# A mixture kernel's gate-weight table built in two halves, one of them in the middle of the group before

## The chip, the cores and the metric

The kernel runs on 8 cores of one Trainium2 chip, one program per core without communication. The metric is the device time of the slowest core in microseconds (us).

## The reference, cut to what matters

One decoder layer: attention in two head groups, then PEER, a retrieval over 128 x 128 single-neuron experts. The change acts in PEER alone.

```python
D_MODEL = 1024; PEER_HEADS = 8; PEER_N_KEYS = 128; PEER_TOPK = 16
def chunk(xc):                       # tokens (after RMSNorm)
    q = (xc @ w_query).reshape(PEER_CHUNK, PEER_HEADS, 2, PEER_SUBKEY_DIM)
    s = jnp.einsum('chpd,hpnd->chpn', q, sub_keys).astype(jnp.float32)
    s1, i1 = lax.top_k(s[:, :, 0], PEER_TOPK)
    s2, i2 = lax.top_k(s[:, :, 1], PEER_TOPK)
    ...                              # best 16 of the 256 sums: e1, e2 (keys), best
    experts = e1 * PEER_N_KEYS + e2
    g = jax.nn.softmax(best, axis=-1)
    act = jax.nn.gelu(jnp.einsum('cd,chkd->chk', xc, u[experts]), approximate=False)
    return jnp.einsum('chk,chkd->cd', (g * act).astype(v.dtype), v[experts])
h = h + chunk(rms_norm(h))
```

## The kernel before

Each core owns 33 blocks of 128 tokens. In the last stage it takes them in eleven groups of three blocks (384 tokens). It does not gather experts: it computes all 16,384 hidden values of every token, in 128 chunks of 128 experts, and multiplies them by a dense table of gate weights that is zero outside the chosen experts. For each token the table is the product of two one-hot masks of VectorE (128 columns each, one of them scaled by the gates), summed over the 128 choices by one matmul; four tokens share a PSUM buffer, which ScalarE casts and transposes into `Wg` in SBUF. Then each chunk takes eight matmuls (`h_mm`), a Gelu on ScalarE, a product with its row of `Wg` on VectorE, and six matmuls into the accumulators (`v_mm`), which run two chunks behind. Build and `h_mm` use the same two PSUM buffers `BK`, and three blocks of accumulators take the other six banks. All operations are recorded first and then sorted, engine by engine, by a list scheduler that uses estimated durations; the dependencies are those of the order in which the program records them.

Of the kernel before, what the change touches and what calls it, by code (L numbers as in the profile page):

```python
# [9 lines left out]
BF16 = mybir.dt.bfloat16  # L10
U32 = mybir.dt.uint32
AF = mybir.ActivationFunctionType
ALU = mybir.AluOpType
# [268 lines left out]
def build(NOWN, debug=False, phases="ABC", skip_c2=False):  # L282
# [8 lines left out]
    def dsc(name, shape, dt):  # L291
        return nc.dram_tensor(name, list(shape), dt, kind=skind)
# [13 lines left out]
    UB = dsc("UB", [32, 128, 8, 512], BF16)  # L306
    VB = dsc("VB", [32, 128, 4, 1024], BF16)
    XT = dsc("XT", [NOWN, 128, 8, 128], BF16)
    dUB, dVB = ([Buf() for _ in range(32)] for _ in range(2))
# [24 lines left out]
    with ExitStack() as ges:  # L334
# [3 lines left out]
        def sb(es, shape, dt=F32):  # L338
            ncnt[0] += 1
            return Tile(es.enter_context(nc.sbuf_tensor(f"t{ncnt[0]}", list(shape), dt)))  # L340

        def ps(es, shape, dt=F32):
            ncnt[0] += 1
            per_bank = 512 if dt == F32 else 1024
            n = int(np.prod(shape[1:]))
            nb_ = -(-n // per_bank)
            t = es.enter_context(nc.psum_tensor(f"p{ncnt[0]}", [128, nb_ * per_bank], dt))
            v = t[:, 0:n]
            if len(shape) == 3:
                v = v.rearrange("p (a b) -> p a b", a=shape[1])  # L350
            return Tile(v)
# [6 lines left out]
        def nel(ap):  # L358
            n = 1
            for s_ in ap.shape[1:]:  # L360
                n *= int(s_)
            return n

        def act(fn, r, w, dur=0.3):
            S.op("act", fn, r, w, dur)
# [4 lines left out]
        def pe(fn, r, w, dur=0.15):  # L370
            S.op("pe", fn, r, w, dur)

        def A(out, in_, func, r, w, **kw):
            act(lambda e: e.activation(out=out, in_=in_, func=func, **kw), r, w, 0.25 + nel(out) * 0.00075)  # L374

        def TT(out, in0, in1, op, r, w, eng="dve"):
            S.op(eng, lambda e: e.tensor_tensor(out=out, in0=in0, in1=in1, op=op), r, w, 0.12 + nel(out) * 0.0016)  # L377

        def TS(out, in0, s1, s2, op0, op1, r, w, eng="dve"):
            if op1 is None:  # L380
                S.op(eng, lambda e: e.tensor_scalar(out=out, in0=in0, scalar1=s1, scalar2=None, op0=op0), r, w,  # L381
                     0.12 + nel(out) * 0.001)
            else:
                S.op(eng, lambda e: e.tensor_scalar(out=out, in0=in0, scalar1=s1, scalar2=s2, op0=op0, op1=op1), r, w,  # L384
                     0.12 + nel(out) * 0.001)
# [12 lines left out]
        def CP(eng, out, in_, r, w):  # L398
            if eng == "act":
                act(lambda e: e.copy(out=out, in_=in_), r, w, 0.25 + nel(out) * 0.00075)  # L400
            else:
                S.op(eng, lambda e: e.tensor_copy(out=out, in_=in_), r, w,  # L402
                     (0.12 + nel(out) * 0.00105) if eng == "dve" else (0.3 + nel(out) * 0.0006))

        def MM(out, lhsT, rhs, start, stop, r, w):
            pe(lambda e: e.matmul(out, lhsT, rhs, start=start, stop=stop), r, w, 0.1 + nel(rhs) * 0.00052)  # L406
# [4 lines left out]
        def DMA(eng, out, in_, r, w):  # L411
            S.dma(eng, lambda e: e.dma_start(out=out, in_=in_), r, w, 2.5 + nel(out) * 128 * 4 / 1.0e5)  # L412
# [235 lines left out]
        for es in phase("B"):  # L648
# [68 lines left out]
            for i in range(NOWN):  # L717
# [7 lines left out]
                for kb in range(0, last + 1):  # L725
# [11 lines left out]
                    t = kb - 2 * i  # L737
# [101 lines left out]
        for es in phase("C"):  # L839
          T = NOWN * 128  # L840
          E1T = sb(es, [128, T], BF16)
          E2T = sb(es, [128, T], BF16)
          GGT = sb(es, [128, T], BF16)
          iotaf = sb(es, [128, 128])
          S.op("pool", lambda e: e.iota(iotaf.t[:, :], pattern=[[1, 128]], base=0, channel_multiplier=0,  # L845
                                        allow_small_or_imprecise_dtypes=True), [], [iotaf])
          with ExitStack() as es1:
            es_outer = es
            es = es1
# [132 lines left out]
            es = es_outer  # L982
          S.defer = True
          GB = 3
          NGRP = 0 if skip_c2 else -(-NOWN // GB)
          Wg = sb(es, [128, 128, GB * 128], BF16)
          xg = sb(es, [128, 8, GB * 128], BF16)
          hg = [sb(es, [128, D]) for _ in range(GB)]
          ust = [sb(es, [128, 8, 512], BF16) for _ in range(2)]
          vst = [sb(es, [128, 4, 1024], BF16) for _ in range(2)]  # L990
          gl = [sb(es, [128, GB * 128], BF16) for _ in range(3)]
          wa = [sb(es, [128, GB * 128], BF16) for _ in range(3)]
          At = [sb(es, [128, 128], BF16) for _ in range(4)]
          Bt = [sb(es, [128, 128], BF16) for _ in range(4)]
          yo = sb(es, [128, D])
          ACC = [ps(es, [128, D]) for _ in range(GB)]
          BK = [ps(es, [128, 512]) for _ in range(2)]
          ldn = [0]
          for grp in range(NGRP):
              blks = list(range(grp * GB, min(NOWN, (grp + 1) * GB)))  # L1000
              nb_ = len(blks)
              G = nb_ * 128
              for j, bi in enumerate(blks):
                  DMA("sp", xg.t[:, :, j * 128:(j + 1) * 128], XT[bi], [dXT[bi]], [xg])
                  DMA("sp", hg[j].t[:, :], H2[bi], [dH2[bi]], [hg[j]])
              for t0 in range(0, G, 4):
                  bk = BK[(t0 // 4) % 2]
                  bkv = bk.t[:, :].rearrange("p (a b) -> p a b", a=4)
                  for tt in range(4):
                      tg = grp * GB * 128 + t0 + tt  # L1010
                      a_, b_ = At[(t0 + tt) % 4], Bt[(t0 + tt) % 4]
                      TS(a_.t[:, :], iotaf.t[:, :], E1T.t[:, tg:tg + 1], GGT.t[:, tg:tg + 1], ALU.is_equal, ALU.mult,
                         [iotaf, E1T, GGT], [a_])
                      TS(b_.t[:, :], iotaf.t[:, :], E2T.t[:, tg:tg + 1], None, ALU.is_equal, None, [iotaf, E2T], [b_])
                      MM(bkv[:, tt, :], b_.t[:, :], a_.t[:, :], True, True, [a_, b_], [bk])
                  CP("act", Wg.t[:, :, t0:t0 + 4].rearrange("p n t -> p t n"), bkv, [bk], [Wg])
              def load_w(gq):
                  DMA("sp", ust[gq % 2].t[:, :, :], UB[gq], [dUB[gq]], [ust[gq % 2]])
                  DMA("pool", vst[gq % 2].t[:, :, :], VB[gq], [dVB[gq]], [vst[gq % 2]])

              def h_mm(c):
                  gq, cc = divmod(c, 4)
                  k_ = gq % 2
                  bk = BK[c % 2]
                  for kc in range(8):
                      MM(bk.t[:, 0:G], ust[k_].t[:, kc, cc * 128:(cc + 1) * 128], xg.t[:, kc, 0:G], kc == 0, kc == 7,
                         [ust[k_], xg], [bk])
                  A(gl[c % 3].t[:, 0:G], bk.t[:, 0:G], AF.Gelu, [bk], [gl[c % 3]])
                  TT(wa[c % 3].t[:, 0:G], gl[c % 3].t[:, 0:G], Wg.t[:, c, 0:G], ALU.mult, [gl[c % 3], Wg], [wa[c % 3]])
                  return k_  # L1030

              def v_mm(c, k_):
                  cc = c % 4
                  for j in range(nb_):
                      for half in range(2):
                          MM(ACC[j].t[:, half * 512:(half + 1) * 512], wa[c % 3].t[:, j * 128:(j + 1) * 128],
                             vst[k_].t[:, cc, half * 512:(half + 1) * 512], c == 0, c == 127, [wa[c % 3], vst[k_]], [ACC[j]])

              load_w(0)
              load_w(1)  # L1040
              pendv = []
              for c in range(128):
                  k_ = h_mm(c)
                  pendv.append((c, k_))
                  if len(pendv) > 2:
                      v_mm(*pendv.pop(0))
                  if c % 4 == 1 and c > 4 and c // 4 + 1 < 32:
                      load_w(c // 4 + 1)
              while pendv:
                  v_mm(*pendv.pop(0))  # L1050
              for j, bi in enumerate(blks):
                  TT(yo.t[:, :], ACC[j].t[:, :], hg[j].t[:, :], ALU.add, [ACC[j], hg[j]], [yo])
                  DMA("sp", y[bi], yo.t[:, :], [yo], [])
# [109 lines left out]
```

How the kernel before makes its waits and increments, by code:

```python
    def _run(self, lst, eng):  # L246
        for w, fn, s, inc in lst:
            for sw, v in w:
                eng.wait_ge(self.sems[sw], v)
            if fn is not None:
                fn(eng).then_inc(self.sems[s], inc)
```

## Time and profile before

| | |
|---|---|
| time, median of 3 runs | 14874.56 us (14867.5 to 14944.38) |
| profiled execution | 15049.77 us |
| span of its slowest core (core 3) | 15048.0 us |
| TensorE matmuls busy | 8907.2 us (59%) |
| VectorE busy | 5788.0 us (38%) |
| ScalarE busy | 6724.6 us (45%) |
| mean granted TensorE clock, core 3 | 0.744 |

The span runs from the first to the last instruction of the slowest core; busy shares are averages over stages with different limits. The stage that the change touches takes up the last two fifths of the span. Instructions carry the line of the helper that records them: L406 is a matmul, L400 a copy on ScalarE, L381 and L384 the two forms of the mask operation on VectorE, L374 an activation, L377 a product of two tensors.

### The profile page before, as it was taken

How to read it: one execution, taken by the hardware profiler on the slowest of the kernel's cores; microseconds unless marked ns; L12 is line 12 of the kernel's file. 1: busy time of each engine (PE TensorE's matmuls, PEld its weight loads, DVE VectorE, ACT ScalarE, POOL GpSimd, SP SyncE). 2: the span in 40 equal slices, each digit the busy share in tenths (PEclk: the TensorE clock that was granted, in tenths of full speed). 3: DMA queues.
4: the chain of work that ended last, by engine and by line, in shares of the span. 5: the costliest groups of instructions: out<-in, count | busy, mean ns of one | idle time of the engine just before them, and what ended most of it. 6: DMA issues, size and time to landing. Idle time of an engine off the chain costs nothing. (4 is left out here: it accounts for less than half of the span.)

```text
span 15048.0 us, 240616 instructions; the slowest of 8 cores (14814.2 to 15048.0 us)
## 1 busy us (share of the span) xinstructions
PE 8907.2 (59%) x72628; PEld 5448.6 (36%) x72628; DVE 5788.0 (38%) x19383; ACT 6724.6 (45%) x9498; POOL 634.7 (4%) x702
## 2 busy tenths in 40 slices
PE   4555456777777776111111185966957758659659
PEld 2222234555555554111111142433424324324334
DVE  4555510000000001777777725244153352452451
ACT  4444424456676776000000436255264463562662
POOL 0000022210000000000000000000000000000000
PEclk7666567579999998555555576867868769769779
DMA  3222189987777776000000032422424324225224
GB/s 90 64 65 61 48 265 295 296 266 220 219 229 223 232 233 207 10 11 11 11 10 4 18 126 78 176 82 109 160 74 147 115 84 181 104 87 190 89 102 172
DMA packets 461954, 1942.85 MB, mean 129 GB/s; under 512 B 91872, under 2 KB 129504, under 8 KB 360224
## 3 DMA queue, kind: packets, MB, share of 16 engines
q1 hardware_dynamic: 367008, 1357.01, 26.9%
q0 software_dynamic: 93696, 570.46, 11.6%
q8 instruction: 628, 10.29, 0.3%
q14 instruction: 622, 5.10, 0.1%
HBM read 1762.65 MB, written 164.63 MB: 128 GB/s over the span
## 5 line engine op out<-in xcount | busy, mean ns | idle before, releaser
L406 PE MATMUL p<-t 128*128 128x129 bf16 (+8 forms) x69922 | 8598.8, 278 | 4998.4 <-ACT t L400 1886.0
L406 PEld LDWEIGHTS p<-t 128*128 128x128 bf16 (+2 forms) x69922 | 5197.7, 104 | 8321.3 <-issue 6260.2
L374 ACT ACTIVATE t<-p 128x512 bf16<-128x512 f32 (+1 forms) x5896 | 3062.7, 573 | 4427.6 <-PE p L406 4417.4
L400 ACT CAST t<-p 128x512 bf16<-128x512 f32 (+2 forms) x1188 | 2630.6, 2214 | 2173.9 <-PE p L406 2081.7
L377 DVE TENSOR_TENSOR t<-t 128x384 bf16<-128x384 bf16 (+10 forms) x3159 | 1665.0, 528 | 3701.8 <-PE p L406 3263.7
L384 DVE TENSOR_SCALAR t<-t 128x128 bf16<-128x128 f32 x4224 | 1445.8, 342 | 627.2 <-PE p L406 620.4
L803 DVE RECIPROCAL t<-p 128x4 f32<-128x4 f32 x66 | 12.1, 183 | 3353.3 <-PE p L406 3353.3
L381 DVE TENSOR_SCALAR t<-t 128x128 bf16<-128x128 f32 (+2 forms) x4306 | 1207.9, 281 | 27.4 <-DMA t<-biasd 8.1
L409 PE MATMUL p<-t 128*128 128x128 bf16 (+1 forms) x2706 | 343.3, 289 | 1125.0 <-DVE t L377 890.2
L400 ACT COPY t<-p 128x1024 bf16<-128x1024 bf16 (+8 forms) x792 | 580.3, 737 | 712.6 <-PE p L409 381.5
L374 ACT ACTIVATE t<-t 128x8 f32<-128x8 f32 (+6 forms) x1255 | 430.9, 349 | 909.3 <-DVE t L396 396.7
L409 PEld LDWEIGHTS p<-t 128*128 128x128 bf16 (+1 forms) x2706 | 254.7, 144 | 1260.3 <-issue 1244.6
L402 POOL CAST t<-t 128x512 bf16<-128x512 f32 (+4 forms) x177 | 354.4, 2003 | 4270.4 <-PE p L409 2024.9
L412 POOL DMA_DIRECT2D t<-VB x352 | 186.1, 529 | 6774.4 <-PE p L406 6336.6
L389 DVE SCALAR_TENSOR_TENSOR t<-t 128x1024 bf16<-128x1024 f32 (+4 forms) x297 | 253.2, 853 | 548.4 <-ACT t L400 267.0
L396 DVE TENSOR_REDUCE t<-t 128x8 f32<-128x512 f32 (+4 forms) x363 | 398.2, 1097 | 35.3 <-ACT t L374 4.0
L377 DVE TENSOR_TENSOR t<-p,t 128x256 bf16<-128x256 f32 (+4 forms) x264 | 164.8, 624 | 310.0 <-PE p L406 286.5
L402 DVE CAST t<-p 128x512 bf16<-128x512 f32 (+1 forms) x99 | 86.2, 871 | 401.0 <-ACT t L400 388.6
L934 DVE FIND_INDEX8 t<-t 128x8 uint32<-128x128 f32 x528 | 138.5, 287 | 0.0
L931 DVE FIND_INDEX8 t<-t 128x8 uint32<-128x128 f32 x528 | 138.5, 286 | 0.0
L925 DVE MATCH_REPLACE8 t<-t 128x128 f32<-128x128 f32 x528 | 138.2, 276 | 0.0
L845 POOL IOTA t<- 128x128 f32 x1 | 0.2, 238 | 2713.9 <-POOLq L256 2713.9
(39 smaller groups left out, 1158.0 us busy)
## 6 DMA issues: line engine op xcount, KB each, us to landing
t<-KV SPq DMA_DIRECT2D x1122, 643.0 KB, 5.2
t<-VB POOLq DMA_DIRECT2D x352, 1024.0 KB, 6.4
t<-UB SPq DMA_DIRECT2D x352, 1024.0 KB, 6.8
t<-peer_uT POOLq DMA_DIRECT2D x32, 2048.0 KB, 25.6
t<-peer_v POOLq DMA_DIRECT2D x32, 2048.0 KB, 36.5
t<-hseq SPq DMA_DIRECT2D x66, 512.0 KB, 4.1
t<-hown SPq DMA_DIRECT2D x66, 512.0 KB, 4.3
t<-H SPq DMA_DIRECT2D x66, 512.0 KB, 3.9
```

Source lines behind the costliest of these rows:

```text
L374: act(lambda e: e.activation(out=out, in_=in_, func=func, **kw), r, w, 0.25 + nel(out) * 0.00075)
L377: S.op(eng, lambda e: e.tensor_tensor(out=out, in0=in0, in1=in1, op=op), r, w, 0.12 + nel(out) * 0.0016)
L381: S.op(eng, lambda e: e.tensor_scalar(out=out, in0=in0, scalar1=s1, scalar2=None, op0=op0), r, w, 0.12 + nel(out) * 0.001)
L384: S.op(eng, lambda e: e.tensor_scalar(out=out, in0=in0, scalar1=s1, scalar2=s2, op0=op0, op1=op1), r, w, 0.12 + nel(out) * 0.001)
L389: dve(lambda e: e.scalar_tensor_tensor(out=out, in0=in0, scalar=sc, in1=in1, op0=op0, op1=op1), r, w, 0.12 + nel(out) * 0.0016)
L396: dve(lambda e: e.tensor_reduce(out=out, in_=in_, axis=AX.X, op=ALU.add), r, w, 0.12 + nel(in_) * 0.00105)
L400: act(lambda e: e.copy(out=out, in_=in_), r, w, 0.25 + nel(out) * 0.00075)
L402: S.op(eng, lambda e: e.tensor_copy(out=out, in_=in_), r, w, (0.12 + nel(out) * 0.00105) if eng == "dve" else (0.3 + nel(out) * 0.0006))
L406: pe(lambda e: e.matmul(out, lhsT, rhs, start=start, stop=stop), r, w, 0.1 + nel(rhs) * 0.00052)
L409: pe(lambda e: e.transpose(out, in_, ident), r, w, 0.2)
L412: S.dma(eng, lambda e: e.dma_start(out=out, in_=in_), r, w, 2.5 + nel(out) * 128 * 4 / 1.0e5)
L931: dve(lambda e, h=h, p=p: e.max_index(out=ix.t[:, h, p, 0:8], in_max=t16.t[:, h, p, 0:8], in_values=sc.t[:, 2 * h + p, :]), [sc, t16s[h][p ...
```

## The change

`Wg` becomes two tiles of 64 keys, `WH[0]` and `WH[1]`. `build_half` builds one of them: per token a mask of 64 columns and one of 128, eight tokens to a PSUM buffer. A group's first half is recorded before chunk 64 of the group before it, its second half at the start of its own group. The mask buffers go from four pairs to eight, and the rotation of `BK` is counted across builds and chunks.

```diff
@@ -983,53 +983,70 @@
           S.defer = True
           GB = 3
           NGRP = 0 if skip_c2 else -(-NOWN // GB)
-          Wg = sb(es, [128, 128, GB * 128], BF16)
+          WH = [sb(es, [128, 64, GB * 128], BF16) for _ in range(2)]
           xg = sb(es, [128, 8, GB * 128], BF16)
           hg = [sb(es, [128, D]) for _ in range(GB)]
           ust = [sb(es, [128, 8, 512], BF16) for _ in range(2)]
           vst = [sb(es, [128, 4, 1024], BF16) for _ in range(2)]
           gl = [sb(es, [128, GB * 128], BF16) for _ in range(3)]
           wa = [sb(es, [128, GB * 128], BF16) for _ in range(3)]
-          At = [sb(es, [128, 128], BF16) for _ in range(4)]
-          Bt = [sb(es, [128, 128], BF16) for _ in range(4)]
+          At = [sb(es, [128, 64], BF16) for _ in range(8)]
+          Bt = [sb(es, [128, 128], BF16) for _ in range(8)]
           yo = sb(es, [128, D])
           ACC = [ps(es, [128, D]) for _ in range(GB)]
           BK = [ps(es, [128, 512]) for _ in range(2)]
-          ldn = [0]
-          for grp in range(NGRP):
-              blks = list(range(grp * GB, min(NOWN, (grp + 1) * GB)))
+          bkn = [0]
+          abn = [0]
+
+          def grp_blocks(grp):
+              return list(range(grp * GB, min(NOWN, (grp + 1) * GB)))
+
+          def build_half(grp, hv):
+              G = len(grp_blocks(grp)) * 128
+              for t0 in range(0, G, 8):
+                  bk = BK[bkn[0] % 2]
+                  bkn[0] += 1
+                  bkv = bk.t[:, :].rearrange("p (a b) -> p a b", a=8)
+                  for tt in range(8):
+                      tg = grp * GB * 128 + t0 + tt
+                      a_, b_ = At[abn[0] % 8], Bt[abn[0] % 8]
+                      abn[0] += 1
+                      TS(a_.t[:, :], iotaf.t[:, 64 * hv:64 * hv + 64], E1T.t[:, tg:tg + 1], GGT.t[:, tg:tg + 1],
+                         ALU.is_equal, ALU.mult, [iotaf, E1T, GGT], [a_])
+                      TS(b_.t[:, :], iotaf.t[:, :], E2T.t[:, tg:tg + 1], None, ALU.is_equal, None, [iotaf, E2T], [b_])
+                      MM(bkv[:, tt, :], b_.t[:, :], a_.t[:, :], True, True, [a_, b_], [bk])
+                  CP("act", WH[hv].t[:, :, t0:t0 + 8].rearrange("p n t -> p t n"), bkv, [bk], [WH[hv]])
+
+          def load_w(gq):
+              DMA("sp", ust[gq % 2].t[:, :, :], UB[gq], [dUB[gq]], [ust[gq % 2]])
+              DMA("pool", vst[gq % 2].t[:, :, :], VB[gq], [dVB[gq]], [vst[gq % 2]])
+
+          NGRP_ = NGRP
+          if NGRP_ > 0:
+              build_half(0, 0)
+          for grp in range(NGRP_):
+              blks = grp_blocks(grp)
               nb_ = len(blks)
               G = nb_ * 128
               for j, bi in enumerate(blks):
                   DMA("sp", xg.t[:, :, j * 128:(j + 1) * 128], XT[bi], [dXT[bi]], [xg])
                   DMA("sp", hg[j].t[:, :], H2[bi], [dH2[bi]], [hg[j]])
-              for t0 in range(0, G, 4):
-                  bk = BK[(t0 // 4) % 2]
-                  bkv = bk.t[:, :].rearrange("p (a b) -> p a b", a=4)
-                  for tt in range(4):
-                      tg = grp * GB * 128 + t0 + tt
-                      a_, b_ = At[(t0 + tt) % 4], Bt[(t0 + tt) % 4]
-                      TS(a_.t[:, :], iotaf.t[:, :], E1T.t[:, tg:tg + 1], GGT.t[:, tg:tg + 1], ALU.is_equal, ALU.mult,
-                         [iotaf, E1T, GGT], [a_])
-                      TS(b_.t[:, :], iotaf.t[:, :], E2T.t[:, tg:tg + 1], None, ALU.is_equal, None, [iotaf, E2T], [b_])
-                      MM(bkv[:, tt, :], b_.t[:, :], a_.t[:, :], True, True, [a_, b_], [bk])
-                  CP("act", Wg.t[:, :, t0:t0 + 4].rearrange("p n t -> p t n"), bkv, [bk], [Wg])
-              def load_w(gq):
-                  DMA("sp", ust[gq % 2].t[:, :, :], UB[gq], [dUB[gq]], [ust[gq % 2]])
-                  DMA("pool", vst[gq % 2].t[:, :, :], VB[gq], [dVB[gq]], [vst[gq % 2]])
-
-              def h_mm(c):
+              build_half(grp, 1)
+
+              def h_mm(c, G=G):
                   gq, cc = divmod(c, 4)
                   k_ = gq % 2
-                  bk = BK[c % 2]
+                  bk = BK[bkn[0] % 2]
+                  bkn[0] += 1
                   for kc in range(8):
                       MM(bk.t[:, 0:G], ust[k_].t[:, kc, cc * 128:(cc + 1) * 128], xg.t[:, kc, 0:G], kc == 0, kc == 7,
                          [ust[k_], xg], [bk])
                   A(gl[c % 3].t[:, 0:G], bk.t[:, 0:G], AF.Gelu, [bk], [gl[c % 3]])
-                  TT(wa[c % 3].t[:, 0:G], gl[c % 3].t[:, 0:G], Wg.t[:, c, 0:G], ALU.mult, [gl[c % 3], Wg], [wa[c % 3]])
+                  TT(wa[c % 3].t[:, 0:G], gl[c % 3].t[:, 0:G], WH[c // 64].t[:, c % 64, 0:G], ALU.mult,
+                     [gl[c % 3], WH[c // 64]], [wa[c % 3]])
                   return k_
 
-              def v_mm(c, k_):
+              def v_mm(c, k_, nb_=nb_):
                   cc = c % 4
                   for j in range(nb_):
                       for half in range(2):
@@ -1040,6 +1057,8 @@
               load_w(1)
               pendv = []
               for c in range(128):
+                  if c == 64 and grp + 1 < NGRP_:
+                      build_half(grp + 1, 0)
                   k_ = h_mm(c)
                   pendv.append((c, k_))
                   if len(pendv) > 2:
```

## Rows read from the trace of the kernel before

**Rows 1.** Costliest groups of instructions, 9780 to 9900 us (inside a build), core 3.

```profile
line engine op names shapes xcount | busy us, mean ns | idle before us <-releasers
L400 ACT CAST t<-p 128x512 bf16<-128x512 f32 x49 | 119.3, 2434 | 4.3
L384 DVE TENSOR_SCALAR t<-t 128x128 bf16<-128x128 f32 x190 | 65.0, 342 | 29.3 <-PE p L406 29.2
...
```

**Rows 2.** Timeline of VectorE in that build: start us, duration us, instruction.

```profile
9850.24 0.34 DVE L384 TENSOR_SCALAR t<-t 128x128 bf16<-128x128 f32 x1
9850.50 0.28 DVE L381 TENSOR_SCALAR t<-t 128x128 bf16<-128x128 f32 x1
9850.69 0.34 DVE L384 TENSOR_SCALAR t<-t 128x128 bf16<-128x128 f32 x1
...
```

**Rows 3.** Stretches of compute, core 3: busy us by engine, granted clock, DMA.

```profile
core 3: us, PE busy (x) PEld busy (x) DVE busy (x) ACT busy (x) POOL busy (x), PEclk, DMA share, GB/s
9400.00:9425.00 25.00, 25.00 (x138) 13.40 (x137) 3.58 (x10) 4.90 (x10) 1.15 (x3) 1.00 0.53 208
...
9475.00:9500.00 25.00, 25.00 (x113) 12.07 (x112) 2.87 (x8) 3.72 (x9) 1.06 (x2) 0.81 0.47 169
...
```

## The prediction

> In the stage that the change touches, build and compute alternate. The build is bound by ScalarE: its evictions run back to back at 2.43 us for four tokens, with 4.3 us of idle time in 49 of them, while VectorE waits 29 us for the matmuls [rows 1]. In compute TensorE is busy without a gap [rows 3].
>
> The change keeps the number of evictions, 96 in a group, and their 512 elements, since each takes eight tokens of half the keys. But both halves need the one-hot of the second key, so VectorE makes 768 masks of 128 columns and 768 of 64 in a group, in place of 384 and 384. A pair of masks now takes 0.45 us from start to start, 0.26 for the weighted one and 0.19 for the other [rows 2]. If the 64 columns save about a quarter of the first, a pair is an estimated 0.39 us and eight are 3.1 us, more than the eviction beside them: VectorE becomes the bound of the build. That is (3.1 - 2.5) x 96 = 58 us a group, 640 us in eleven groups.
>
> Nor does much come to lie beside compute. The build and the first-layer matmuls take turns on the same two PSUM buffers in program order, so the matmuls of chunk 64 wait until 47 of the 48 rounds in front of them are evicted, and only two chunks of second-layer matmuls are left to fill that time. The second break costs a few us more in each group, say 60 us in all. The granted clock falls from 1.00 to 0.81 within compute [rows 3]; two shorter stretches may shift that either way, by some 100 us.
>
> The strongest way to the other side: the engines' queues do slip the first half of the build under the compute. That would hide 48 x 2.5 = 120 us in ten groups, less some 300 us of added masks in the other half: about 14,000 us.
>
> I predict 15,560 us, with 15,280 to 15,950 as the range; chances 0.07 faster, 0.03 within 0.5%, 0.90 slower.

## Result and profile after

The changed kernel takes 15847.43 us (median of 10 runs, 15756.72 to 15924.02), beside 14934.57 us for the kernel before in 10 runs (14867.5 to 15039.74). The ratio is 1.0605, with a 95% interval of 1.0568 to 1.0643: slower by 6%. Some runs of these kernels fall into a slower state: ratios with an interval compare the other runs alone, while the medians of the experiments below are over all their runs.

| | before | after |
|---|---|---|
| profiled execution | 15049.77 us | 15777.69 us |
| span of its slowest core | 15048.0 us (core 3) | 15776.1 us (core 6) |
| span of core 6 | 14818.3 us | 15776.1 us |
| VectorE busy | 5788.0 us | 7331.5 us |
| ScalarE busy | 6724.6 us | 6724.9 us |

First the page of the kernel after: its two largest groups of masks and the group of evictions (line, engine, operation, output and input, count, then busy us and mean ns, then the idle time before them and what ended it).

```profile
L400 ACT CAST t<-p 128x512 bf16<-128x512 f32 (+2 forms) x1188 | 2631.4, 2215 | 3102.6 <-PE p L406 3102.5
...
L384 DVE TENSOR_SCALAR t<-t 128x64 bf16<-128x64 f32 x8448 | 2587.2, 306 | 13.5 <-PE p L406 9.9
L381 DVE TENSOR_SCALAR t<-t 128x128 bf16<-128x128 f32 (+1 forms) x8530 | 2371.4, 278 | 29.5 <-DMA t<-biasd 14.5
...
```

The same three groups on the page of the kernel before:

```profile
L400 ACT CAST t<-p 128x512 bf16<-128x512 f32 (+2 forms) x1188 | 2630.6, 2214 | 2173.9 <-PE p L406 2081.7
...
L384 DVE TENSOR_SCALAR t<-t 128x128 bf16<-128x128 f32 x4224 | 1445.8, 342 | 627.2 <-PE p L406 620.4
...
L381 DVE TENSOR_SCALAR t<-t 128x128 bf16<-128x128 f32 (+2 forms) x4306 | 1207.9, 281 | 27.4 <-DMA t<-biasd 8.1
...
```

The evictions are as many and as long as before; the masks are twice as many. A narrow mask lasts 306 ns, where the wide one lasted 342 [rows 1]: half the columns save a tenth of the duration.

The same groups inside one build (9700 to 9800 us, core 6), which answer to [rows 1]:

```profile
L400 ACT CAST t<-p 128x512 bf16<-128x512 f32 x30 | 73.1, 2435 | 27.5 <-PE p L406 27.5
L384 DVE TENSOR_SCALAR t<-t 128x64 bf16<-128x64 f32 x239 | 72.1, 302 | 0.0
L381 DVE TENSOR_SCALAR t<-t 128x128 bf16<-128x128 f32 x240 | 65.6, 274 | 0.0
L406 PE MATMUL p<-t 128*128 128x64 bf16 x240 | 50.8, 211 | 49.8 <-DVE t L381 37.4 <-DVE t L384 9.4
...
```

The roles have changed over. Before, ScalarE idled 4.3 us in 49 evictions and VectorE waited 29 us for TensorE; now VectorE never waits, and ScalarE idles 27.5 us in 30 evictions, waiting for matmuls that wait for masks. Thirty rounds in 100 us make 3.3 us a round.

The timeline of that build (start us, duration us, instruction) shows the pace, beside [rows 2]:

```profile
9700.01 0.31 DVE L384 TENSOR_SCALAR t<-t 128x64 bf16<-128x64 f32 x1
...
9700.23 0.28 DVE L381 TENSOR_SCALAR t<-t 128x128 bf16<-128x128 f32 x1
...
9700.42 0.31 DVE L384 TENSOR_SCALAR t<-t 128x64 bf16<-128x64 f32 x1
...
9700.59 2.43 ACT L400 CAST t<-p 128x512 bf16<-128x512 f32 x1 [0.92 <-PE p L406]
...
9703.94 2.43 ACT L400 CAST t<-p 128x512 bf16<-128x512 f32 x1 [0.92 <-PE p L406]
...
```

A pair of masks takes 0.41 to 0.42 us from start to start (the first here from 9700.01 to 9700.42), and the eviction starts every 3.35 us. It still lasts 2.43 us, and waits 0.92 us for the next round.

One more table, of stretches of the kernel after (us, busy time by engine, granted clock, DMA), beside [rows 3]: the last of a compute stretch, the one where the next half of a build begins, and two of that half.

```profile
core 6: us, PE busy (x) PEld busy (x) DVE busy (x) ACT busy (x) POOL busy (x), PEclk, DMA share, GB/s
...
9625.00:9650.00 25.00, 24.89 (x135) 13.32 (x136) 3.58 (x10) 4.90 (x10) 1.59 (x3) 1.00 0.48 179
9650.00:9675.00 25.00, 20.73 (x113) 9.81 (x113) 13.69 (x62) 11.00 (x9) 1.11 (x2) 0.95 0.53 201
9675.00:9700.00 25.00, 12.67 (x60) 6.22 (x60) 25.00 (x120) 18.25 (x8) 0.00 (x0) 0.50 0.01 2
9700.00:9725.00 25.00, 12.55 (x61) 6.20 (x60) 25.00 (x121) 17.98 (x8) 0.00 (x0) 0.50 0.00 1
...
```

The half in the middle of the group stands alone: in its stretches TensorE has some 60 matmuls in 25 us, all for masks, and hardly any data moves (1 or 2 GB/s), while VectorE is busy all the time. Apart from its first and last few microseconds nothing of it lies beside compute.

Summed over the stage, a build being counted from the start of its first eviction to the end of its last, core 6 spends 2681 us in builds before and 3583 us after (+902); between them and behind the last one it spends 3682 us and 3672 us. So all the time that the stage lost is in the builds. Core 6's span grew by 958 us; the 66 us that this leaves lie ahead of the first build, in the stages that the change does not touch.

### The profile page after: what moved, and what is told of

Read it like the earlier page. It is cut to its first block and busy times, and to the rows that moved or that the text cites. A ratio compares the mean times of both kernels' runs of the same rounds, so it can differ in the third digit from the quotient of the medians.

```text
span 15776.1 us, 273434 instructions; the slowest of 8 cores (15709.4 to 15776.1 us)
## 1 busy us (share of the span) xinstructions
PE 9741.4 (62%) x76379; PEld 5824.8 (37%) x76852; DVE 7331.5 (46%) x27831; ACT 6724.9 (43%) x9498; POOL 635.9 (4%) x702
## 5 line engine op out<-in xcount | busy, mean ns | idle before, releaser
L406 PE MATMUL p<-t 128*128 128x384 bf16 (+9 forms) x73673 | 9430.7, 268 | 4885.4 <-DVE t L396 1685.5
L406 PEld LDWEIGHTS p<-t 128*128 128x128 bf16 (+2 forms) x74146 | 5574.0, 103 | 8667.4 <-issue 6528.1
L377 DVE TENSOR_TENSOR t<-t 128x384 bf16<-128x384 bf16 (+10 forms) x3159 | 1673.4, 531 | 3482.9 <-PE p L406 2996.2
L384 DVE TENSOR_SCALAR t<-t 128x64 bf16<-128x64 f32 x8448 | 2587.2, 306 | 13.5 <-PE p L406 9.9
L381 DVE TENSOR_SCALAR t<-t 128x128 bf16<-128x128 f32 (+1 forms) x8530 | 2371.4, 278 | 29.5 <-DMA t<-biasd 14.5
L377 DVE TENSOR_TENSOR t<-p,t 128x256 bf16<-128x256 f32 (+4 forms) x264 | 164.7, 624 | 310.9 <-PE p L406 281.3
```

## Experiments

**Both halves at the start of their group** (the break taken back, all else kept).

```diff
-          if NGRP_ > 0:
-              build_half(0, 0)
...
+              build_half(grp, 0)
               build_half(grp, 1)
...
-                  if c == 64 and grp + 1 < NGRP_:
-                      build_half(grp + 1, 0)
```

> Both halves are built at the start of their own group, one behind the other; the masks, the eight tokens to a buffer and the rotation of the buffers stay as changed. Theory: VectorE's masks set the round (eight pairs of 0.42 us), so a group's build stays at about 321 us, as in the first group of the changed kernel, which has both halves in one stretch, and the time at about 15,800 us: 1.055 to 1.06 of the kernel before. Rival: the break in the middle of the group is what costs (draining, refilling, the clock); then the time falls back to within 1% of the kernel before, under 15,100 us.

Measured: 15894.87 us, ratio 1.0572 (1.0467 to 1.0676). The builds sum to 3578 us on core 6, beside 3583 us with the break; evictions start every 3.35 us (median) in both. The break costs next to nothing, and where a half that is recorded in one piece stands does not matter.

**The second mask left out.** The second-key mask is made for the first eight tokens only.

```diff
-                      TS(b_.t[:, :], iotaf.t[:, :], E2T.t[:, tg:tg + 1], None, ALU.is_equal, ...)
+                      if abn[0] <= 8:
+                          TS(b_.t[:, :], iotaf.t[:, :], E2T.t[:, tg:tg + 1], None, ALU.is_equal, ...)
```

> The changed kernel, with the masks of the second key made for the first eight tokens only and used for all tokens: that part of the computation is left out, while every matmul, eviction and the break in the middle of the group stay. VectorE then has eight masks of 64 columns in a round, 8 x 0.22 = 1.8 us, as much as in the kernel before. Theory: the round falls to ScalarE's eviction, 2.45 to 2.55 us, the build of a group from 326 to about 250 us, the time to about 15,000 us (1.00 to 1.01 of the kernel before). Rival: the round of eight matmuls, their hand-over to ScalarE or the break is what costs; then rounds stay above 3 us and the time above 15,500 us.

Measured: 14985.98 us (four runs, 14821.38 to 15159.07), beside 15024.89 us (seven runs, 14899.19 to 15151.08) for the kernel before, run beside it. The loss is gone. The groups of 9000 to 9500 us, core 6:

```profile
L400 ACT CAST t<-p 128x512 bf16<-128x512 f32 x77 | 187.4, 2434 | 14.5 <-PE p L406 8.0
...
L384 DVE TENSOR_SCALAR t<-t 128x64 bf16<-128x64 f32 x624 | 146.9, 308 | 44.2 <-PE p L406 43.6
...
```

ScalarE is the bound again and VectorE waits for TensorE. The builds sum to 2678 us, what they took before the change. The halves, the rounds of eight matmuls and the break are all still there, so none of them carries the loss.

**The kernel before with the masks of the changed one.** One table, four tokens to a buffer, the build at the start. The second copy of the wide mask is made and waited for, but not used.

```diff
-                      TS(a_.t[:, :], iotaf.t[:, :], E1T..., GGT..., ALU.is_equal, ALU.mult, ..., [a_])
-                      TS(b_.t[:, :], iotaf.t[:, :], E2T..., None, ALU.is_equal, None, ..., [b_])
-                      MM(bkv[:, tt, :], b_.t[:, :], a_.t[:, :], True, True, [a_, b_], [bk])
+                      ah, b2 = Ah[(t0 + tt) % 4], B2[(t0 + tt) % 4]
+                      for v, bb in ((0, b_), (1, b2)):
+                          TS(ah[v].t, iotaf.t[:, 64 * v:64 * v + 64], E1T..., GGT..., ..., [ah[v]])
+                          TS(bb.t[:, :], iotaf.t[:, :], E2T..., None, ALU.is_equal, None, ..., [bb])
+                      MM(bkv[:, tt, :], b_.t[:, :], a_.t[:, :], True, True, [ah[0], ah[1], b_, b2], [bk])
```

> The kernel before, with one table, four tokens to a buffer and the whole build at the start of the group, but with the masks of the changed kernel: the weighted mask in two pieces of 64 columns, and the mask of the second key made twice (the second copy is only waited for). Theory: four tokens take 8 x 0.42 = 3.35 us on VectorE, more than the 2.43 us eviction, so the build grows from 243 to about 321 us a group and the time to about 15,800 us (1.055 to 1.06). Rival: what costs is in the split of the table, the rounds of eight matmuls or the break, not in the masks; then the time stays within 1% of the kernel before, under 15,100 us.

Measured: 15856.29 us, beside 15024.89 us, ratio 1.0604 (1.0498 to 1.071). The groups of 9000 to 9500 us, core 6:

```profile
L400 ACT CAST t<-p 128x512 bf16<-128x512 f32 x96 | 233.9, 2436 | 97.1 <-PE p L406 91.1 <-DVE t L377 6.0
L384 DVE TENSOR_SCALAR t<-t 128x64 bf16<-128x64 f32 x768 | 229.6, 299 | 0.5 <-PE p L406 0.5
L381 DVE TENSOR_SCALAR t<-t 128x128 bf16<-128x128 f32 x768 | 207.8, 271 | 0.0
...
```

The masks alone, put into the old kernel, bring the whole loss: ScalarE idles 97.1 us in 96 evictions, VectorE 0.5 us, and the builds sum to 3584 us.

**A PSUM buffer for each** (the builds in one, the chunks in the other).

```diff
-                  bk = BK[bkn[0] % 2]      # in build_half
-                  bkn[0] += 1
+                  bk = BK[0]
...
-                  bk = BK[bkn[0] % 2]      # in h_mm
-                  bkn[0] += 1
+                  bk = BK[1]
```

> The changed kernel, with one PSUM buffer for the builds alone and the other for the chunks alone, instead of both in turns for both. Theory: it is the common rotation that puts the build and the compute one behind the other; without it the recorded order lets them run beside each other, and although a round can't be shorter than VectorE's 3.35 us and both have a single buffer, a group falls from 657 us to about 470, the time to about 13,800 us (13,200 to 14,600). Rival: the engines are too full, or the order of the queues keeps the build in front; then the build still stands alone, with no matmuls of compute in it, and the time stays at 15,500 us or above.

Measured: 16670.04 us, ratio 1.11 (1.102 to 1.1181). The overlap that was expected did not come. The groups of 9900 to 10040 us, inside a build, core 3:

```profile
L384 DVE TENSOR_SCALAR t<-t 128x64 bf16<-128x64 f32 x292 | 90.3, 309 | 14.4 <-PE p L406 14.4
L400 ACT CAST t<-p 128x512 bf16<-128x512 f32 x37 | 90.0, 2434 | 52.7 <-PE p L406 52.7
L381 DVE TENSOR_SCALAR t<-t 128x128 bf16<-128x128 f32 x291 | 81.5, 280 | 0.3
L406 PE MATMUL p<-t 128*128 128x64 bf16 x288 | 40.2, 212 | 98.6 <-DVE t L381 84.8 <-ACT t L400 10.9 <-DVE t L384 2.7
...
```

In 140 us VectorE makes 583 masks and not one of the chunks' products (L377). Two lines of the timeline, ScalarE and VectorE, show a chunk that waits:

```profile
9889.47 0.82 ACT L374 ACTIVATE t<-p 128x384 bf16<-128x384 f32 x1
...
10048.42 0.89 DVE L377 TENSOR_TENSOR t<-t 128x384 bf16<-128x384 bf16 x3
```

Three Gelus run as the build begins, the third at 9889.47 us, and fill the three Gelu buffers. Their products follow only at 10048.42 us, some 160 us later, when nearly all the masks of the build are made. By the program, the list scheduler gives a free engine the ready operation that was recorded first; with masks recorded 48 rounds ahead, VectorE almost always has one ready (it waits 14.4 us in these 140). With a single buffer each, both kinds of work also became slower: evictions start every 3.83 us (median), and core 6 spends 4082 us between and behind the builds.

**One round before each chunk.** All work and the common rotation of the changed kernel, another order of recording.

```diff
...
-              build_half(grp, 1)
...
-                  if c == 64 and grp + 1 < NGRP_:
-                      build_half(grp + 1, 0)
+                  if c < 48:
+                      build_half(grp, 1, [8 * c])            # the round of eight tokens from 8 * c on
+                  elif 64 <= c < 112 and grp + 1 < NGRP_:
+                      build_half(grp + 1, 0, [8 * (c - 64)])
```

> The changed kernel with all its masks, matmuls, evictions and its common rotation of the two PSUM buffers; only the order of recording differs: one round of the build is recorded before each chunk, the second half before chunks 0 to 47 of its own group and the next group's first half before chunks 64 to 111, in place of 48 rounds in a row. Theory: build and compute stand one behind the other because 48 rounds are recorded in front of the next chunk, and then VectorE's queue and the buffers serve them first; with one round between two chunks a round and a chunk run side by side in about 4.2 us (bounds: 3.35 us of masks and a 0.36 us product on VectorE; 3.9 us of a round on a single buffer), in place of 3.35 + 2.6 = 5.95 us. That saves about 48 x 1.7 x 2 = 165 us a group and gives about 14,100 us (13,400 to 14,900), with 0.75 the chance of under 15,300. Rival: the engines are too full or hand over too slowly for both, and a pair takes as long as one behind the other; then the time stays at 15,500 us or above.

Measured: 13818.36 us, beside 15061.5 us, ratio 0.9173 (0.9124 to 0.9223). Stretches of core 6 (columns as above) and the groups of 9650 to 9750 us:

```profile
9650.00:9700.00 50.00, 49.14 (x284) 26.90 (x288) 48.35 (x223) 35.87 (x26) 1.58 (x3) 1.00 0.43 147
...
```

```profile
L384 DVE TENSOR_SCALAR t<-t 128x64 bf16<-128x64 f32 x209 | 64.5, 309 | 0.0
L400 ACT CAST t<-p 128x512 bf16<-128x512 f32 x26 | 63.5, 2442 | 28.3 <-PE p L406 28.3
...
L374 ACT ACTIVATE t<-p 128x384 bf16<-128x384 f32 x26 | 21.4, 821 | 0.0
L377 DVE TENSOR_TENSOR t<-t 128x384 bf16<-128x384 bf16 x26 | 9.3, 359 | 3.5 <-ACT t L374 1.6
...
```

Now 26 rounds and 26 chunks share 100 us, 3.8 us for one of each, with TensorE and VectorE both busy almost all the time. The common buffers did not stand in the way, and neither did full engines. But VectorE is busy 48.35 of 50 us and no group of its masks waits for anything, so the doubled masks leave it next to nothing to spare here too.

## Why the prediction was right, and where its terms were off

**The main cause.** The change splits the gate-weight table by first keys, so each half needs the mask of the second key of every token once more: 768 wide masks in a group in place of 384, and 768 narrow ones in place of 384 wide. VectorE, which had waited in the build, became its bound. The eviction on ScalarE kept its 2.43 us, but started every 3.35 us in place of every 2.52. On one core the eleven groups' builds grew from 2681 to 3583 us, and the rest of the stage stayed (3682 and 3672 us); the kernel's time grew from 14934.57 to 15847.43 us. Two runs show that it is the masks. With the second mask left out, and everything else of the change kept, the kernel took 14985.98 us, beside 15024.89 us for the kernel before, and its builds summed to 2678 us. With only the masks of the change put into the old kernel, it took 15856.29 us, and its builds summed to 3584 us.

**VectorE becomes the bound of the build: right, and its term too small.** The prediction took the narrow mask to save a quarter of its 0.26 us, made a round of 3.1 us of it and 640 us in all. The trace has 0.223 us from start to start for 64 columns and 0.257 for 128: a saving of 0.034 us, about an eighth. So a pair costs 0.42 us and a round 3.35 us. Against 2.52 us before, that is 0.83 x 96 = 80 us a group and 880 us in eleven; the builds grew by 902. So this term was some 260 us too small. It had help in landing as near as it did: the 60 us that the forecast put on a second break, and that were not found, made up for part of it. The time still came out 287 us above the forecast of 15,560, and 60 us of these lie in the kernel before, which took 14934.57 us in ten runs and 14874.56 us in the three from which the forecast started. (The forecast's own terms, 14,874.56 + 640 + 60, sum to 15,575.)

The Trainium skill's page "VectorE: DVE Perf Modes" (Mode 2×_2P — use both read ports for one tensor) says that a one-tensor operation on fp32 data in SBUF can take two elements a cycle; with its clock of 0.96 GHz, 64 columns fewer would save an estimated 33 ns. The trace agrees, with 34 ns.

**A second break costs some 60 us: not found.** With both halves built back to back at the start of their group the kernel took 15894.87 us, and its builds summed to 3578 us, beside 3583 us with one half built in the middle of the group before. The break is free to within a microsecond a group.

**The granted clock may shift the time by 100 us either way: small beside the loss, and its cause open.** In the profiled execution of the kernel before, one core's compute ran at 1.00 (2.4 GHz) and in part at 0.81, and the stage outside its builds took 3876 us; on another core, whose compute held 1.00, it took 3682 us. In the profiled execution of the changed kernel both of these cores need 3672 us. So a core that was slowed before got back some 200 us in this one execution, and its builds still lost some 900. That the shorter stretches are the reason is not shown: in another run of the changed kernel one core had a mean clock of 0.730 and took 15997.5 us, while another had 0.742 and took 15767.6 us.

**Nothing comes to lie beside compute: right, but for a reason that was only half of it.** The prediction named the two PSUM buffers that build and chunks use in turns. With a buffer for each, the kernel still did one after the other and took 16670.04 us: in 140 us of such a build VectorE made 583 masks and not one product for the chunks, though three Gelus were done and their products waited some 160 us. With the buffers shared as in the change, and one round of the build recorded before each of 96 chunks in a group instead of 48 rounds in a row, it took 13818.36 us, 0.9173 of the kernel before. So it is the recorded order: 48 rounds in front of the next chunk go first, in VectorE's queue as in the buffers. That the list scheduler prefers what was recorded first is read from the program; the run shows the order that came of it.

**The way to the other side** was that the queues would slip the first half of the build under the compute, for some 14,000 us. This change did not do it, but the work fits beside it: recorded round by round, a round and a chunk together take 3.8 us, where they took 3.35 and 2.6 us one behind the other (333 us for 128 chunks).

## What to carry to other kernels

Before splitting a table or a tile, count what every part must make again, and price it on the engine that has the least slack once the work is doubled, not on the one that is the bound now: an engine at three quarters of a round becomes the bound when its instructions double. A mask of half the width costs far more than half, so take the price from the start-to-start times of two widths. And recording a block of work earlier is no overlap: if dependencies and queues keep the recorded order, the block must be recorded piece by piece between the pieces of the work that it is to run beside.

## What the runs showed of the hardware

- A VectorE mask operation of 128 x 64 starts 0.223 us before the next one, of 128 x 128 0.257 us; with one scalar operand and one operation in place of two of each, 128 x 128 takes 0.196 us. Between these two widths most of the price does not depend on the width.
- An eviction of 128 x 512 from PSUM that writes each element to another row of the table, 768 bytes from the last, takes 2.43 us on ScalarE, whether four tokens of 128 keys or eight of 64 are in the buffer; a plain activation of mostly 128 x 512 elements takes 0.57 us in the same kernel. Whether the scattered writes are the reason was not tried.
- With one round recorded before each chunk, a granted clock of 1.00 held through mixed stretches with TensorE busy 49 of 50 us on core 6; in the same execution core 2, on the other die, stood at 0.81 in like stretches (49.7 of 50 us). The mean over the span was 0.786 on core 2's die and 0.820 on core 6's.
- The lower clock did not come to a whole die at once. In the profiled execution of the kernel before, the compute of the second to fifth groups took 359 to 361 us on cores 2 and 3 (at 0.81 in part), and 333 or 334 us on cores 0 and 1 of the same die.
